# Projection, four mixers and output projection of the second block as one program

**Trace summary.** How to read it: one execution, slowest core, us unless ns; L and a number is a source line. 1 busy time by engine, 2 the same in 40 slices (tenths; PEclk the granted TensorE clock), 3 DMA queues, 4 the chain that set the end, 5 groups by cost and what they waited for, 6 DMA issues and landing times. The chain is left out here.

```text
span 2942.6 us, 57193 instructions
## 1 busy us (share of the span) xinstructions
PE 2712.1 (92%) x17384; PEld 2423.4 (82%) x17384; DVE 2088.4 (71%) x4674; ACT 1481.8 (50%) x2884; POOL 220.9 (8%) x168
## 2 busy tenths in 40 slices
PE   7989989989985899899999999976999899999997
PEld 6759988679874899899988888855999899988886
DVE  5757767567667658977767777676569777777776
ACT  5545555545432445456655555524454466555554
POOL 0000000000020034400000000200144100000000
PEclk9999999999985999999999999977999999999999
DMA  5225553246540557655567777612577555577775
GB/s 190 85 65 172 184 191 101 72 131 184 184 166 1 162 179 229 188 159 174 174 204 233 232 232 233 206 57 79 154 229 215 158 173 176 171 233 234 234 233 180
DMA packets 194020, 504.57 MB, mean 171 GB/s; under 512 B 22528, under 2 KB 88320, under 8 KB 192512
## 3 DMA queue, kind: packets, MB, share of 16 engines
q1 hardware_dynamic: 193920, 503.33, 55.2%
HBM read 468.64 MB, written 34.60 MB: 171 GB/s over the span
## 5 line engine op out<-in xcount | busy, mean ns | idle before, releaser
L182 DVE TENSOR_TENSOR w_lo<-w_raw,w_hi 128x512 fp32r<-128x512 f32 (+2 forms) x1432 | 973.3, 684 | 341.8 <-ACT w_hi L173 321.4
L173 ACT ACTIVATE w_hi<-w_raw 128x512 fp32r<-128x512 f32 (+2 forms) x1592 | 927.1, 621 | 267.4 <-PE banks_right L217 136.8
L215 PE MATMUL up_up<-hT_hi,w_hi 128*128 128x256 f32 x2048 | 594.4, 290 | 26.8 <-DVE w_lo L182 20.7
L217 PE MATMUL up_up<-hT_hi,w_lo 128*128 128x256 f32 x2048 | 581.6, 284 | 0.0
L216 PE MATMUL up_up<-hT_lo,w_hi 128*128 128x256 f32 x2048 | 581.1, 284 | 0.0
L215 PEld LDWEIGHTS up_up<-hT_hi,w_hi 128*128 128x128 f32 x2048 | 394.8, 193 | 31.2 <-DVE w_lo L182 24.0
L227 PE MATMUL banks_left<-w_hi,expert_hi 128*128 128x512 f32 x1024 | 407.6, 398 | 7.8 <-DVE w_lo L182 7.8
L228 PE MATMUL banks_left<-w_lo,expert_hi 128*128 128x512 f32 x1024 | 406.9, 397 | 0.0
L229 PE MATMUL banks_left<-w_hi,expert_lo 128*128 128x512 f32 x1024 | 406.9, 397 | 0.0
L216 PEld LDWEIGHTS up_up<-hT_lo,w_hi 128*128 128x128 f32 x2048 | 394.4, 193 | 0.0
L217 PEld LDWEIGHTS up_up<-hT_hi,w_lo 128*128 128x128 f32 x2048 | 393.7, 192 | 0.0
(11 more groups left out here) (366 smaller groups left out, 4162.3 us busy)
## 6 DMA issues: line engine op xcount, KB each, us to landing
w_raw<-in_peer_u_c SPq DMA_DIRECT2D x256, 512.0 KB, 3.6
w_raw<-in_peer_v SPq DMA_DIRECT2D x256, 512.0 KB, 3.6
w_raw<-in_w_up_c SPq DMA_DIRECT2D x88, 512.0 KB, 3.7
expert_gelu_held<-expert_gelu SPq DMA_DIRECT2D x256, 128.0 KB, 1.8
expert_back<-expert_gelu_held SPq DMA_DIRECT2D x256, 128.0 KB, 3.4
w_raw<-in_w_down SPq DMA_DIRECT2D x44, 512.0 KB, 4.3
w_raw<-in_w_in_r SPq DMA_DIRECT2D x40, 512.0 KB, 3.6
w_raw<-in_w_in_c SPq DMA_DIRECT2D x32, 512.0 KB, 3.7
```

The source lines that it names most:

```text
L173: self.nc.scalar.activation(self.w_hi[:, k % SLOTS, 0:width], self.raw_half(k, width), ACT.Copy).then_inc(self.sem("w_hi_done"), 1)
L182: self.nc.vector.tensor_tensor(self.w_lo[:, k % SLOTS, 0:width], self.raw_half(k, width), self.w_hi[:, k % SLOTS, 0:width].bitcast(F32), A ...
L215: self.nc.tensor.matmul(bank, hi, self.hT_hi[:, c, :], start=(c == 0), stop=False)
L217: last = self.nc.tensor.matmul(bank, lo, self.hT_hi[:, c, :], start=False, stop=(c == DC - 1))
```

**Timings so far.**

| what | value |
|---|---|
| time, median of three runs (lowest to highest) | 2945.5 us (2943.68 to 2945.87) |
| the profiled execution: its own time | 2944.41 us |
| the profiled execution: span in the profile | 2942.6 us |
| TensorE matmul busy | 2712.1 us (92%) |
| TensorE weight load busy | 2423.4 us (82%) |
| VectorE busy | 2088.4 us (71%) |
| ScalarE busy | 1481.8 us (50%) |
| GpSimd busy | 220.9 us (8%) |
| read from memory | 468.64 MB, 171 GB/s over the span |

**Reference program.**

```python
def second_block(...):                      # DEPTH = 2 layers, SEQ = 256, D_MODEL = 1024
    for l in range(DEPTH):
        proj = x @ w_in[l]
        (sc_b, sc_c, sc_h, m_cq, m_ckv, m_kr, cf_a, cf_g, sw_q, sw_k, sw_v) = jnp.split(proj, pts, axis=-1)
        y_sc = short_conv_mixer(sc_b, sc_c, sc_h, sc_conv_w[l])          # 3 taps
        y_mla = mla_attention(m_cq, m_ckv, m_kr, positions, ...)         # 4 heads, causal
        y_cf = conformer_conv(cf_a, cf_g, cf_dw_w[l], ...)               # 31 taps, layer norm, silu
        y_sw = swa_sink_attention(sw_q, sw_k, sw_v, ...)                 # 4 heads, window of 128, sink
        mix = jnp.concatenate([y_sc, y_mla, y_cf, y_sw], axis=-1)
        mix = rms_norm_2(mix.reshape(b, s, MIX_HEADS, MIX_HEAD_DIM), ...).reshape(b, s, MIX_WIDTH)
        h = layer_norm(ALPHA * x + mix @ w_out[l], ln1_g[l], ln1_b[l])
        x = layer_norm(ALPHA * h + peer_ffn(h, ...), ln2_g[l], ln2_b[l])
    return x

def reference(...):
    x = first_block(...)                    # two layers of its own; not touched by the change
    return second_block(x, ...)
```

**Modification.** For each layer of the second block the input projection, the four mixers, their normalisation and the output projection become one program, `SecondMiddle`. Every engine walks through 55 moments: 52 dense halves (row block 0, the four conformer tiles, row block 1, the six short-convolution tiles, 16 output halves) and three pauses ahead of the 49th half; the steps of the mixers hang on the moments. ScalarE keeps two halves ahead. GpSimd makes the low parts of halves 18 to 41 (24 of them), VectorE the others. The scores of the first 128 queries use 128 keys only, so that six groups of 512 scores take the place of eight. ScalarE takes over the copies of the turned probabilities, of the row and channel products, and of the turned heads. The gain of the mix normalisation is applied at the eviction of its transposes, as before. The rows for the layer norm after it are loaded later, beside the query projection.

```diff
+def second_pieces(I, l):
+    rows, tiles = second_weights(I, l)
+    row = lambda b: [(rows[b][j], ROW2[b][1]) for j in range(DC // 2)]
+    col = lambda order: [(tiles[j], 512) for j in order]
+    return row(0) + col(SecondMiddle.CF_TILES) + row(1) + col(SecondMiddle.SC_TILES)
+class SecondMiddle:
+    AHEAD = 2
+    PAUSES = {48: 3}
+    BY_POOL = range(18, 42)
+    CF_TILES, SC_TILES = (8, 9, 6, 7), (2, 3, 4, 5, 0, 1)
+    OUT_ORDER = (2, 3, 6, 7, 0, 1, 4, 5)
+    MIX_JOB = {2: 0, 3: 0, 6: 1, 7: 1, 0: 2, 1: 2, 4: 3, 5: 3}
+    MW, SW = ROW2[0][1], ROW2[1][1]
+    TAPS = {17: 2, 18: 2, 19: 2, 20: 2, 21: 2}
...
+        row = lambda b: [("row", b, c) for c in range(DC)]
+        col = lambda n, count: [("col", n + i, h) for i in range(count) for h in range(2)]
+        self.plan = row(0) + col(0, 4) + row(1) + col(4, 6)
+        self.n_in = len(self.plan)
+        self.widths = [ROW2[i][1] if kind == "row" else 512 for kind, i, _ in self.plan] + [512] * (2 * DC)
+        self.nh = len(self.widths)
...
+        self.row_banks = lambda b: (left, right)[b][:, 0:2]
+        self.col_bank = lambda n: (left if n < 4 else right)[:, 2 + n % 2, 0:SEQ]
+        self.s_bank = lambda i: left[:, i]
+        self.t_bank, self.o_bank = left[:, 2], left[:, 3]
+        self.acc = right
...
+    def gpsimd(self, pool):
+        for k in self.BY_POOL:
+            self.K.split_lo_too(pool, self.k0h + k, self.widths[k])
...
+    def scalar(self, act):
+        K, A, used = self.K, self.K.nc.scalar, self.K.sem("w_used")
+        side = Beside(self.scalar_steps(act))
+        self.entry.scalar(act)
+        for v, k in enumerate(self.moments()):
+            if k is not None and EARLY <= k + self.AHEAD < self.nh:
+                K.split_hi(act, self.k0h + k + self.AHEAD, self.widths[k + self.AHEAD])
+            if k is not None and k < self.n_in:
+                kind, i, part = self.plan[k]
+                if kind == "col" and part == 1:
+                    act.wait_ge(used, self.k0h + k + 1)
+                    tile = (self.CF_TILES + self.SC_TILES)[i]
+                    A.activation(self.chans[:, tile, :], self.col_bank(i), ACT.Copy).then_inc(self.col_free, 1)
+                if kind == "row" and part == DC - 1:
+                    act.wait_ge(used, self.k0h + k + 1)
+                    c0, w = (0, self.MW) if i == 0 else (self.MW, self.SW)
+                    for t in range(TT):
+                        A.activation(self.rows[:, t, c0:c0 + w], self.row_banks(i)[:, t, 0:w],
+                                     ACT.Copy).then_inc(self.row_free, 1)
+            side.at(v)
+        side.rest()
+    def vector(self, dve):
+        K = self.K
+        side = Beside(self.vector_steps(dve))
+        self.entry.vector(dve)
+        for v, k in enumerate(self.moments()):
+            if k is not None and EARLY <= k + self.AHEAD < self.nh and k + self.AHEAD not in self.BY_POOL:
+                K.split_lo(dve, self.k0h + k + self.AHEAD, self.widths[k + self.AHEAD], in_turn=True)
+            side.at(v)
+        side.rest()
+    def tensor(self, pe):
+        K, k0, S = self.K, self.k0h, self.S
+        side = Beside(self.tensor_steps(pe))
+        acc = by_token(self.acc)
+        self.entry.tensor(pe)
+        for v, k in enumerate(self.moments()):
+            if k is not None and k < self.n_in:
+                kind, i, part = self.plan[k]
+                if kind == "row":
+                    if i == 0:
+                        self.entry.chunk_ready(pe, part)
+                    w = self.widths[k]
+                    K.row_half(pe, k0 + k, part, [self.row_banks(i)[:, t, 0:w] for t in range(TT)], w)
+                else:
+                    if i >= 2 and part == 0:
+                        pe.wait_ge(self.col_free, i - 1)
+                    K.col_half(pe, k0 + k, self.col_bank(i))
+            elif k is not None:
+                i, h = divmod(k - self.n_in, 2)
+                c = self.OUT_ORDER[i]
+                if i == 0 and h == 0:
+                    pe.wait_ge(self.row_free, 4)
+                    pe.wait_ge(self.col_free, 10)
+                if h == 0:
+                    pe.wait_ge(S["lo"], self.MIX_JOB[c] + 1)
+                K.out_half(pe, k0 + k, *self.out_parts(c), acc, h, start=(i == 0), stop=(i == DC - 1))
+            side.at(v)
+        side.rest()
+    def units(self, g):
+        if g % 3 == 0:
+            return [(0, h) for h in range(4)], P
+        return [(1, 2 * (g % 3 - 1) + u) for u in range(2)], SEQ
...
+    def tensor_steps(self, pe):
+        K, S, T = self.K, self.S, self.K.nc.tensor
+        ident = K.ident[:]
+        mT, sT = self.mT, self.sT
+        MH, SH = M_HEADS, S_HEADS
...
+        def scores(g, bank):
+            units, w = self.units(g)
+            for u, (t, h) in enumerate(units):
+                q, k = (mT[:, h, :], mT[:, MH + h, :]) if g < 3 else (sT[:, h, :], sT[:, SH + h // 2, :])
+                ins = T.matmul(self.s_bank(bank)[:, u * w:(u + 1) * w], q[:, t * P:(t + 1) * P], k[:, 0:w], start=True, stop=True)
+            ins.then_inc(S["scored"], 1)
...
+        def values(g):
+            pe.wait_ge(S["p_out"], g + 1)
+            if g == 3:
+                pe.wait_ge(S["freed"], 1)
+            units, w = self.units(g)
+            n = w // P
+            for u, (t, h) in enumerate(units):
+                v0 = self.MW + (SH + S_KV + h // 2) * S_DIM
+                for c in range(n):
+                    v = self.mv[:, c, h * M_V:(h + 1) * M_V] if g < 3 else self.rows[:, c, v0:v0 + S_DIM]
+                    ins = T.matmul(self.o_bank[:, t * 256 + h * 64:t * 256 + (h + 1) * 64], self.pt[:, g % 2, u * n + c, :], v,
+                                   start=(c == 0), stop=(c == n - 1))
+            ins.then_inc(S["pv"], 1)
...
+        yield 22
+        pe.wait_ge(S["heads_out"], 4)
+        scores(0, 0)
+        yield 23
+        scores(1, 1)
+        yield 24
+        pe.wait_ge(S["biased"], 1)
+        scores(2, 0)
+        turn(0)
...
+        yield 42
+        mix_job(2)
+        yield 43
+        pe.wait_ge(S["tapped"], CF_K + 1)
+        turn_convs(2)
+        yield 49
+        mix_job(3)
...
+        def turned(g):
+            act.wait_ge(S["p_turned"], g + 1)
+            if g >= 2:
+                act.wait_ge(S["pv"], g - 1)
+            A.activation(self.pt[:, g % 2].rearrange("p c n -> p (c n)"), self.t_bank, ACT.Copy).then_inc(S["p_out"], 1)
...
+    def take_taps(self, dve, count):
+        for s in range(self.taken, min(self.taken + count, CF_K)):
+            dve.wait_ge(self.S["tapped"], s + 1)
+            self.tapped(2, s)
+            self.tapped(3, s).then_inc(self.S["tapped"], 1)
+            self.taken += 1
...
+        def biggest(g, bank):
+            dve.wait_ge(S["scored"], g + 1)
+            if g >= 3:
+                dve.wait_ge(S["exp"], g - 2)
+            units, w = self.units(g)
+            n, t = len(units), units[0][0]
+            by_unit = lambda x: x.rearrange("p (u n) -> p u n", u=n)
...
+        for v in range(17, 52):
+            if v == 23:
+                dve.wait_ge(S["bias_in"], 2 * 16)
+                biggest(0, 0)
+            if v == 24:
+                biggest(1, 1)
+            if v == 25:
+                biggest(2, 0)
+            if v == 28:
+                biggest(3, 0)
+            if v == 29:
+                biggest(4, 1)
+                weighed(0, 256)
+            if v == 30:
+                biggest(5, 0)
+                squares(256)
+                add_up(0)
...
+            if v == 47:
+                dve.wait_ge(S["silu"], 1)
+                squares(512)
+                add_up(3)
+            if v == 48:
+                normed(3, 512)
+            if v == 50:
+                mix_lo(3)
+            self.take_taps(dve, self.TAPS.get(v, 1) if v < 42 else CF_K if v == 42 else 0)
+            yield v + 1
...
+            with ExitStack() as c1:
+                if l:
+                    ln2 = K.sb("ln2_rows", [P, 2 * D], F32, c1)
+                    entry = LayerNormEntry(K, c1, "ln2", ln2_gain, ln2_bias, K.right, by_token(K.left), ROW2[0][1])
+                else:
+                    ln2 = None
+                    entry = TurnEntry(K, "turn4", K.x, None, K.right, by_token(K.left), ROW2[0][1])
+                SecondMiddle(K, c1, l, taps, mix_gain, table, entry, ln2, first_pieces([], q_tiles)).run()
             qT = K.sb("peer_qT", [P, 2 * PH, SEQ], F32, cq)
             keys = K.sb("sub_keys", [P, 2 * PH, NK], F32, cq)
-            with ExitStack() as c1:
-                gains = K.sb("p2_rows", [P, I["rows2"].shape[1]], F32, c1)
-                rows = K.sb("row_products2", [P, TT, ROW2_W], F32, c1)
-                mix = K.sb("mixed2", [P, TT, D], F32, c1)
-                mixn = K.sb("mixed2_normed", [P, TT, D], F32, c1)
-                causal = K.sb("causal", [P, TT, SEQ], F32, c1)
-                window = K.sb("window", [P, TT, S_HEADS, SEQ], F32, c1)
```

(216 more changed lines are left out.)

739 lines of the change are left out of this document (336 added, 403 removed).

**Estimate beforehand.** Short VectorE steps between the projections were taken to set the pace; overlapped, VectorE limits the middle. A layer falls from near 157 to about 109 us, 48 saved, twice, near 98 with rounding: 2847 us, range 2805 to 2885.

**Effect.** Change in run time: -2.8%.

The changed kernel takes 2864.43 us (median of 4 runs, 2860.78 to 2867.88) against 2945.68 us before in the same comparison (4 runs, 2943.68 to 2949.04): a ratio of 0.9723, 95% interval 0.9708 to 0.9739, 81 us less. The profiled execution, the longest of the four with 2867.88 us, has a span of 2865.7 us.

A forecast was written before the change was run, and what follows sets the result against it.

The forecast's parts named there:

- the gap between the two projections is what the change removes: Between input and output projection: short VectorE steps, transfers stopped, about 85 to 90 us a layer, laid over the dense halves.
- the rest of the change hardly counts: Whole change: the sum holds only the overlap, 48 us saved a layer, twice, with no term for anything else.
- a layer takes 157 us before and 109 us after: Each layer: dense 69 us and gap together near 157 us before, about 109 us after, 48 us saved.
- VectorE's amount of work makes the middle longer than the dense halves: Halves 17 to 42: taps 34, scores 10, others 18 us; 62, with waits about 68, 33 us more than dense.
- GpSimd's low parts just keep up with a half: GpSimd beside the dense halves: a low part takes 1382 ns, a half 1.3 us, so it just keeps up.
- the conformer's norms and transposes make a tail: End of the stage: norm, silu, mix norm and transposes in a chain, about 7 us beyond the halves left to hide them.
- the late steps might hold TensorE at its 0.50 clock: Rival, dense halves: at 2.6 us each, 165 us a layer, 2962 us in all; chance of slower 0.04.

**Why the prediction came near, and where its reasons were off.**

The prediction was 2847 us with a range of 2805 to 2885; the kernel took 2864.43 us, 81 us less than before instead of the 98 us forecast. That the number came so near is in part luck: the 98 us were to come from laying the mixer steps over the dense halves alone, which measured 56 us, and 24 to 25 us that the forecast had no term for came from the rest of the change.

**That the gap between the two projections is what the change removes: right, and the main cause of the gain.** Before, 93 us of mixer steps in each layer ran between the dense projections; in the first layer TensorE's granted clock was 0.60 there and the transfers had a share of 0.04. With only the placing of the steps undone (all of them between the input and output halves, everything else of the change kept) the kernel took 2920.2 us: 55.8 us of the 81 go with laying the steps over the dense halves. That is measured against no overlap at all; the kernel before already made some taps beside its input projection.

**That the rest of the change hardly counts: so the sum had it, and missed some 30% of the gain.** The forecast had one term, the overlap. The kernel with the steps in sequence still saved 24 us; its gaps were 81 and 84 us and not 93. Doing the work of the first queries' score groups a second time cost 12.7 us there and 9.3 us in the changed kernel, so skipping the masked keys is worth about that much. The other 12 us or so are a remainder: one program in place of many and the copies moved to ScalarE are the likely sources, but no run shows it or parts those two.

**That a layer takes 157 us before and 109 us after: both too small.** From the first add ahead of the input projection to the first add of the layer norm behind the output projection, the stage of the tables, the first layer measured 174.7 and 131.5 us and the second 183.0 and 143.1. The entry ahead of the first half was in neither sum (5.5 and 5.0 us in the first layer, 12 us in the second, which has a layer norm there); it is nearly the same on both sides and so cancels. Before, the 52 halves of the first layer took 76 us and not 69, and the gap 93 us, not 85 to 90. After, the front (entry and halves 0 to 16) took 34 us, where its 17 halves at 1.3 us are 22; the middle (halves 17 to 42, with most of the mixer steps between them) took 72 us, not 68; the tail (the last halves) took 26 us, not 20. The saving came out as 43 and 40 us a layer instead of 48.

**That VectorE's amount of work makes the middle longer than the dense halves: this step failed.** The sum reached 68 us by adding up VectorE instructions, and 72 us were measured, so it looks confirmed. With 30 of the conformer's 31 taps left out, VectorE's work in the first layer's middle fell from 57.7 to 27.6 us, and the middle shortened only from 72 to 65 us; the two stages lost 7.4 and 13.3 us and the whole kernel 20 us. What the sum missed stands on TensorE. It was given 35 us, for the dense halves alone, but was busy for 58.5 of the 72 us, and without the taps for 56.0 of the 65. The difference of some 23 us is the mixers' own products (turns, scores, values), which lie between the halves and had no term, and what the granted clock of 0.93 costs. TensorE stood idle for 13.5 us with the taps and for 9.0 us without; 5.2 us of either were waits for ScalarE's copies of turned probabilities. So the sum of the middle came near by luck: VectorE's instructions, which it added up, make the middle 7 us longer when some 30 us of them are put in, and not 33. That TensorE's own products hold most of the middle is read from these rows, in which the end of a product is modelled; no run took those products away, and which wait weighs most was not tried.

**That GpSimd's low parts just keep up with a half: right on their length (1367 ns, forecast with 1382), blind to their cost.** With all of GpSimd's low parts moved back to VectorE the kernel took 2862.0 us, the same as with them. In the middle a tap takes 628 ns on the mean with GpSimd's low parts and 464 ns without, and VectorE's busy time there is 57.7 us with them and 58.6 us without: the longer instructions take from it about what it is relieved of.

**That the conformer's norms and transposes make a tail: right, too short by 6 us.** The tail took 26 us, with or without the taps, while its ten halves need 13 us at the dense rate; TensorE's granted clock is 0.71 in its last 10 us. That the norms and transposes are the cause was not tried by a run.

**That the late steps might hold TensorE at its 0.50 clock: did not come.** The granted clock in the first layer is 1.00 in the front, 0.93 in the middle and 0.87 in the tail; it is at 0.50 for short stretches only, as from 930 to 935 us.

**What to carry to other kernels.**

A stage of short dependent steps between two dense ones, with TensorE at a clock of 0.60 and no transfers, is worth overlapping: here that alone was 56 of 81 us. What it costs in the dense stage isn't read from the instructions of one engine: count the steps' own products on TensorE beside its dense halves too (here 58 us busy where the halves need 34), and take an engine's work away in a run, to see whether the stage shortens, before that work is moved or thinned. Work handed to GpSimd is to be charged with what VectorE loses beside it.

**What the runs showed of the hardware.**

VectorE instructions that read two tensors from SBUF, begun while GpSimd made a 128 x 512 float32 difference, mostly lasted until GpSimd was done. In the changed kernel's first layer a tap takes 0.45 to 0.48 us with GpSimd idle; of the eleven that began during a low part of GpSimd, nine took 1.39 to 1.51 us and two 0.47 us (GpSimd's own spans are rough in the profile). A product of 0.69 us took 1.52 and 1.72 us. A small negation with one input, from SBUF to SBUF, did the same: 0.17 us alone, 1.27 us beside GpSimd. Maxima from SBUF, with one input, stayed at 0.69 us, and adds of a bias to scores in PSUM at 0.68 to 0.69 us. Moving 24 low parts of 0.69 us a layer to GpSimd, where each takes 1.37 us, came out at nothing: 2864.4 us with it, 2862.0 us without.
